# Last tokens' projections as unsplit float32 in four column tiles, with a reordered weight stream

**Trace summary.** How to read it: one execution, slowest core, us unless ns; L and a number is a source line. 1 busy time by engine, 2 the same in 40 slices (tenths; PEclk the granted TensorE clock), 3 DMA queues, 4 the chain that set the end, 5 groups by cost and what they waited for, 6 DMA issues and landing times.

```text
span 411.5 us, 6320 instructions; the slowest of 8 cores (406.9 to 411.5 us)
## 1 busy us (share of the span) xinstructions
PE 381.6 (93%) x2388; PEld 264.4 (64%) x2388; DVE 267.5 (65%) x579; ACT 161.5 (39%) x332; POOL 64.5 (16%) x68
## 2 busy tenths in 40 slices
PE   5889999889999999999799889999999999999982
PEld 2566888678888888777687777885454444446320
DVE  3955899887578566998967978856565134434202
ACT  3722545332262445676648536751243110111100
POOL 2420012216502150043800213000000000000000
PEclk9698999989999999999989969999999999999998
DMA  7993533033063204656646753655999899999981
GB/s 229 303 344 123 186 104 102 0 104 97 5 205 104 71 34 123 220 191 184 193 129 229 269 192 123 209 194 194 307 342 335 319 311 342 341 346 338 346 316 26
DMA packets 13323, 83.61 MB, mean 203 GB/s; under 512 B 1579, under 2 KB 1963, under 8 KB 3821
## 3 DMA queue, kind: packets, MB, share of 16 engines
q1 hardware_dynamic: 13293, 83.21, 60.6%
HBM read 82.94 MB, written 0.26 MB: 202 GB/s over the span
## 4 chain that ended last, share of the span: by engine, by line
PE 65%; DVE 23%; DMA 5%; ACT 3%; issue 2%; SPq 0%; DVEq 0%; ACTq 0%
PE acc L937 10%; PE acc L509 5%; PE gb L941 5%; DVE w_l L1339 4%; PE acc L455 4%; DVE w_l L1346 4%; PE acc L457 4%; PE acc L485 4%; PE acc L456 4%; PE acc L486 4%; PE acc L487 4%; DMA ring<-wstream_in 3%; PE gb L655 3%; PE gb L672 2%; DMA x_in<-xT_in 2%
## 5 line engine op out<-in xcount | busy, mean ns | idle before, releaser
L975 ACT CAST w_h<-ring 128x512 fp32r<-128x512 f32 x144 | 86.8, 619 | 85.5 <-PE acc L457 39.3
L1339 DVE TENSOR_TENSOR w_l<-ring,w_h 128x512 fp32r<-128x512 f32 x72 | 54.1, 751 | 18.8 <-ACT w_h L975 18.2
L1346 DVE TENSOR_TENSOR w_l<-ring,w_h 128x512 fp32r<-128x512 f32 x72 | 54.1, 752 | 12.7 <-ACT w_h L975 12.5
L455 PE MATMUL acc<-xg_h,w_h 128*128 128x512 f32 x112 | 47.6, 425 | 2.1 <-DVE w_l L1339 2.1
L485 PE MATMUL acc<-w_h,xw_h 128*128 128x512 f32 x96 | 44.5, 463 | 4.4 <-DVE w_l L1339 4.4
L937 PE MATMUL acc<-ring,r 128*32 128x512 f32 (+1 forms) x384 | 46.9, 560 | 0.0
L1295 POOL TENSOR_TENSOR olev<-lt,msk 128x256 f32<-128x256 f32 x24 | 24.5, 1027 | 131.1 <-DVE lt L1503 80.0
L457 PE MATMUL acc<-xg_h,w_l 128*128 128x512 f32 x112 | 44.9, 401 | 0.0
L456 PE MATMUL acc<-xg_l,w_h 128*128 128x512 f32 x112 | 44.6, 398 | 0.0
L486 PE MATMUL acc<-w_l,xw_h 128*128 128x512 f32 x96 | 39.3, 409 | 0.0
L487 PE MATMUL acc<-w_h,xw_l 128*128 128x512 f32 x96 | 39.0, 406 | 0.0
(11 more groups left out here) (319 smaller groups left out, 640.6 us busy)
## 6 DMA issues: line engine op xcount, KB each, us to landing
ring<-wstream_in SPq DMA_DIRECT2D x74, 1024.0 KB, 9.0
x_in<-xT_in SPq DMA_DIRECT2D x4, 512.0 KB, 8.2
ring<-wstream_in SPq DMA_DIRECT2D x2, 512.0 KB, 9.0
msk<-masks_in SPq DMA_DIRECT2D x1, 832.0 KB, 7.1
cst<-consts_in SPq DMA_DIRECT2D x1, 384.0 KB, 11.6
xres<-xres_in SPq DMA_DIRECT2D x1, 264.0 KB
amask<-amask_in SPq DMA_DIRECT2D x1, 256.0 KB, 21.5
gf<-gf_in SPq DMA_DIRECT2D x1, 256.0 KB, 11.0
```

The source lines that it names most:

```text
L455: pe.matmul(o, wh, xh, start=start, stop=False)
L975: act.copy(w_h[place(p)][:, piece_half(hf)], piece_raw(p, hf)).then_inc(sig["hi_ok"], 1)
L1339: dve.tensor_tensor(w_l[place(p)][:, c], piece_raw(p, 0), w_h[place(p)][:, c].bitcast(F32), ALU.subtract)\
L1346: dve.tensor_tensor(w_l[place(p)][:, c], piece_raw(p, 1), w_h[place(p)][:, c].bitcast(F32), ALU.subtract)\
```

**Starting point.**

| What | Before |
|---|---|
| Time of the profiled execution | 413.3 us |
| Its span on the slowest core (all: 406.9 to 411.5) | 411.5 us |
| Mean granted TensorE clock of that core | 0.966 |
| TensorE matmul busy | 381.6 us, 93% |
| VectorE busy | 267.5 us, 65% |
| ScalarE busy | 161.5 us, 39% |
| Bytes moved, mean rate | 83.61 MB, 203 GB/s |
| ScalarE's high parts (L975), 144 halves | 86.8 us |
| VectorE's low parts (L1339, L1346), 144 halves | 108.2 us |
| Branches, 279.7 to 300 us | 20.3 us, DMA share 0.88 |
| Output projection, 300 to 314 us | 14.0 us, DMA share 0.98 |
| Up projection, 314 to 380.6 us | 66.6 us, DMA share 0.97 |
| Down projection and end, 380.6 to 411.5 us | 30.9 us; TensorE idle for weights 1.7 us |

**Reference program.**

```python
def hybrid_mixer(xn, ...):
    proj = xn @ w_in            # q, k, v and z of the delta rule, b/c/h, q, k, v of attention, 3 gates of width D
    ...
    oa = gated_delta_rule(qa, ka, va, g, beta)
    oa = rmsnorm(oa, gdn_norm) * jax.nn.silu(z_a.reshape(hd))
    ya = oa.reshape(B, T, GDN_WIDTH) @ w_br_a
    yb = (b_gate * causal_dwconv(c_gate * h, conv_sc)) @ w_br_b
    oc = forgetting_attention(qc, kc, vc, logf)
    yc = oc.reshape(B, T, FOX_WIDTH) @ w_br_c
    ga, gb, gcg = jnp.split(jax.nn.sigmoid(gate_logits), 3, axis=-1)
    return (ga * ya + gb * yb + gcg * yc) @ w_o

def conv_glu_ffn(xn, w_up, conv_ffn, w_down):
    h = causal_dwconv(xn @ w_up, conv_ffn)
    gate, up = jnp.split(h, 2, axis=-1)
    return (jax.nn.silu(gate) * up) @ w_down

h = h + hybrid_mixer(rmsnorm(h, norm1_g), ...)
h = h + conv_glu_ffn(rmsnorm(h, norm2_g), ...)
return rmsnorm(h, norm_f)
```

**Patch.** The 12 narrow projections, the branches and w_o are computed in whole float32 straight from the stream, in four column tiles. The last 64 tokens ("own") lie in two tiles of 32 for each half of the columns (256 columns moving), the 32 tokens before them in one tile for each quarter (128 columns moving). Results lie as 128 partitions by 384 columns. Only the 16 units are still split. The projections q, fq and c run among the first eight units; chunk 0 gets b beside four units, chunk 1 four units, chunks 2 and 3 four narrow projections each. Steps are spread over the eight k-steps of each filler instead of four gaps of two. The stream ring has 8 buffers at first and 12 in the end; its order follows the use. Squares of the input move from GpSimd to ScalarE, warm-up matmuls go from 4 to 7, some parameters are reordered on the host.

```diff
-WARM = 4
-RING = 6
+WARM = 7
+RING = 8
+EARLY = [(G_K, 0), (G_K, 1), (G_Q, 0), (G_K, 2), (G_FQ, 0), (G_K, 3), (G_V, 0), (G_V, 1), (G_C, 0), (G_V, 2), (G_V, 3)]
+FILL = [[(G_B, 0)] + [(G_FK, h) for h in range(H)], [(G_FV, h) for h in range(H)],
+        [(G_H, 0), (G_Z, 0), (G_GATE, 0), (G_GATE + 1, 0)], [(G_GATE + j, 0) for j in range(2, 6)]]
-MORE = {2 * G_BR - 4: RING, 2 * G_O: RING + 1}
+BUF_ROWS, BUF_WH, BUF_WL, BUF_KV = range(RING, RING + 4)
+MORE = {24: BUF_WH, 25: BUF_WL, 34: BUF_ROWS, 36: BUF_KV, 37: BUF_KV + 1}
...
-            def moving(a, p, k, xh, xl):
-
-                split_ready(pe, p, k % 2)
-                o, c = acc[a % 2][0:xh.shape[2], :], piece_half(k % 2)
-                h, l = w_h[place(p)][:, c], w_l[place(p)][:, c]
-                pe.matmul(o, xh[:, k, :], h, start=k == 0, stop=False)
-                pe.matmul(o, xh[:, k, :], l, start=False, stop=False)
-                pe.matmul(o, xl[:, k, :], h, start=False, stop=k == KT - 1).then_inc(sig["w_used"], 1)
+            def tiled(o, x, own, halo, w, start, stop):
+
+                for j in range(4):
+                    t = own + j % 2 * HALF
+                    pe.matmul(o[HALF * j:HALF * (j + 1), 0:QRT], x[:, t:t + HALF], w[:, j // 2 * QRT:(j // 2 + 1) * QRT],
+                              start=start, stop=False)
+                for j in range(4):
+                    mm = pe.matmul(o[HALF * j:HALF * (j + 1), QRT:TILED], x[:, halo:halo + HALF], w[:, j * P:(j + 1) * P],
+                                   start=False, stop=stop)
+                return mm
...
-                    moving(a, PIECE0[a] + k // 2, k, xh, xl)
+                    q = ORDER.index((x[0], k // 4))
+                    if k % 4 == 0:
+                        landed(pe, q)
+                    c = k % 4 * GRP
+                    mm = tiled(bank_of(a), xw[:, k, :], HALF, 0, ring[BUFFER[q]][:, c:c + GRP], k == 0, k == KT - 1)
+                    if k % 4 == 3:
+                        mm.then_inc(sig["nar_used"], 1)
...
                 for k in range(H):
                     if gap and k == H - 1:
                         gap()
-                    mm = pe.matmul(acc[a % 2][:, :], src[:, k, :], ring[BUFFER[q]][:, k * GRP:(k + 1) * GRP],
-                                   start=k == 0, stop=k == H - 1)
+                    mm = tiled(acc[a % 2], src[:, k, :], P - OWN, HALF, ring[BUFFER[q]][:, k * GRP:(k + 1) * GRP], k == 0, k == H - 1)
...
-            for u in range(2 * H):
-                unit(u, u, early_gap(u), xg_ready if u == 0 else None, early_bank(u) if u < 2 else None)
+            for x in EARLY:
+                if x in UNITS:
+                    unit(x, early_gap(x), xg_ready if x == EARLY[0] else None)
+                else:
+                    narrow(x, early_gap(x))
...
+            dve.tensor_tensor(xw[:, :, :], x_in[:, :, T - XW:], prm[:, PRM["g1"]].unsqueeze(2).broadcast_to([P, KT, XW]), ALU.mult)\
+               .then_inc(sig["xw_ok"], 1)
```

More of the change, by code:

```diff
@@ L65 @@
 N_DN = -(-KF // KD)
[L66 to L89, removed]
-MORE = {2 * G_BR - 4: RING, 2 * G_O: RING + 1}
+QRT = GRP // 2
+TILED = QRT + P
+XW = OWN + HALF
+EARLY = [(G_K, 0), (G_K, 1), (G_Q, 0), (G_K, 2), (G_FQ, 0), (G_K, 3), (G_V, 0), (G_V, 1), (G_C, 0), (G_V, 2), (G_V, 3)]
+FILL = [[(G_B, 0)] + [(G_FK, h) for h in range(H)], [(G_FV, h) for h in range(H)],
+        [(G_H, 0), (G_Z, 0), (G_GATE, 0), (G_GATE + 1, 0)], [(G_GATE + j, 0) for j in range(2, 6)]]
+WITH_UNITS = (G_K, G_V, G_FK, G_FV)
+A = {}
+UNITS, NARROWS, ORDER = [], [], []
+for _g, _h in EARLY + [x for fill in FILL for x in fill]:
+    A[_g, _h] = len(A)
+    if _g in WITH_UNITS:
+        UNITS.append((_g, _h))
+        if _h % 2 == 0:
+            ORDER.append((_g, _h // 2))
+    else:
+        NARROWS.append(_g)
+        ORDER += [(_g, 0), (_g, 1)]
+A_BR = len(A)
+A_O = A_BR + 6
+Q_BR = len(ORDER)
+ORDER += [(G_BR + j, n) for j in range(3) for n in range(2)]
+Q_O = len(ORDER)
+ORDER += [(G_O + n, kh) for kh in range(2) for n in range(2)]
+Q_UP = len(ORDER)
+ORDER += [(G_UP + j // 2, j % 2) for j in range(2 * N_UP)]
+Q_DN = len(ORDER)
+ORDER += [(G_DN + j // 2, j % 2) for j in range(KF // 2)]
+HALVES = len(ORDER)
+PIECES = [(ORDER.index((g, h // 2)), h % 2 * KT * P) for g, h in UNITS]
+BUF_ROWS, BUF_WH, BUF_WL, BUF_KV = range(RING, RING + 4)
+MORE = {24: BUF_WH, 25: BUF_WL, 34: BUF_ROWS, 36: BUF_KV, 37: BUF_KV + 1}
+Q_LATE = 44
 BUFFER, BEFORE, _turn = [], [], [(s, None) for s in range(RING)]
@@ L131 @@
     "warm_ok": "zeros to warm up on", "v_chain": "VectorE's own: links of chains of small steps",
-    "xsq_pool": "squares by GpSimd", "xsq_act": "squares by ScalarE",
-    "xsum_pool": "first half's squares added", "xsum_ok": "all squares added to two tiles",
+    "xsq_act": "squares of two blocks of the input",
+    "xsum_ok": "squares added to four tiles",
     "rstat_mm": "column sums of squares", "diag_ok": "diagonal tiles of 1 / rms", "rown_mm": "row of 1 / rms", "xgh_ok": "high part of a block of input x gain", "xgl_ok": "its low part",
-    "xw_ok": "split input x gain, last chunk", "wsh_ok": "high part of the narrow weights", "ws2_ok": "their low part", "nar_mm": "narrow products, channel-major",
-    "nar_ok": "their copy", "rh_ok": "half of 1 / rms of the last chunk",
+    "xw_ok": "input x gain, last tokens", "ws2_ok": "high part of the narrow weights, then their low part", "nar_mm": "narrow products, channel-major",
+    "nar_ok": "their copy", "rh_ok": "1 / rms where the narrow projections' tokens lie, and half of it",
     "qy_ok": "last tap of a unit", "ones_ok": "ones as float32r",
@@ L139 @@
     "hi_ok": "high part of half a piece of weights", "lo0_ok": "low part of a piece's first half",
-    "lo1_ok": "low part of its second half", "w_used": "half a piece consumed", "br_mm": "half a branch's output complete",
+    "lo1_ok": "low part of its second half", "w_used": "half a piece consumed",
+    "nar_used": "half of a narrow projection's weights consumed", "br_mm": "half a branch's output complete",
     "qy_tap": "first tap of a unit", "qc_ok": "taps between, two per unit",
     "qth_ok": "tanh(y / 2)", "q_done": "2 silu(y)", "sq_done": "squares of k",
-    "small_mm": "narrow products, turned and both parts added", "colu_ok": "softplus arguments", "eb_done": "exp(-beta), then exp(-|u|)",
-    "abs_ok": "|u|", "ea_ok": "exp(a_log)", "colx": "log decays in token order", "gc_mm": "their sums within the chunk",
+    "small_mm": "narrow products, turned and both parts added", "colu_ok": "softplus arguments", "eb_done": "exp(-beta), |u|, exp(-|u|)",
+    "ea_ok": "exp(a_log)", "colx": "log decays in token order", "gc_mm": "their sums within the chunk",
     "gcc_ok": "those sums, then their exp", "stat_mm": "sums of squares of a head of k",
@@ L148 @@
     "prep_ok": "right sides of the rows", "rows_mm": "rows of cumulated decay and of beta / |k|",
-    "kd0_ok": "decay to the chunk's end, exponent", "kdx_ok": "its exp", "kd1_ok": "its exp / |k|", "dec_ok": "decay matrix", "kb_ok": "k beta / |k|",
+    "kd0_ok": "decay to the chunk's end, exponent", "kd1_ok": "its exp / |k|", "dec_ok": "exp of the decay to the chunk's end, then decay matrix", "kb_ok": "k beta / |k|",
     "kvt_mm": "k and v turned", "vb_ok": "beta v, token-major", "ktok_ok": "k decayed to the chunk's end",
@@ L161 @@
     "fqt_mm": "turned", "fqt_ok": "scaled copy",
-    "fc_ok": "forget tile of a head", "fcr_ok": "with the tiles before", "s_mm": "scores of a head", "msk_ok": "masked",
+    "fcr_ok": "forget tile of a head, then with the tiles before", "s_mm": "scores of a head", "msk_ok": "masked",
     "nmx_ok": "minus the row maximum", "exp_ok": "exp and row sum",
@@ L166 @@
     "sc2_ok": "two more", "bt_mm": "turned", "sc_ok": "short convolution's output",
-    "zth_ok": "tanh(z / 2)",
+    "zth_ok": "tanh(z / 2)", "zt_mm": "turned", "zt_ok": "its copy",
     "o_mm": "outputs from the state and from the chunk",
     "o3_ok": "divided by |q|", "osq_ok": "sums of their squares",
[L170 to L173, removed]
+    "oa_ok": "normed", "oat_mm": "turned", "oat_ok": "times gain and 2 silu(z)",
+    "mg_ok": "a half with two branches (once for each half), then with three", "mgt_mm": "four blocks turned", "mgt_ok": "their copy", "wo_mm": "half of the rows of w_o consumed for half of the columns",
+    "res_ok": "half of the columns of the residual", "rsq_ok": "sums of its squares, own tokens, then those before them", "rf_ok": "1 / rms of the residual",
+    "rt_mm": "four blocks of it turned", "r32_ok": "with the gain",
     "rsum_mm": "those sums where the up projection's rows lie", "up_mm": "half of the rows of w_up of a pair of groups consumed",
-    "uo_ok": "own tokens of a pair copied, normed", "uh_ok": "tokens before them copied, normed",
+    "uo_ok": "own tokens of a pair copied, normed, then the tokens before them",
```

(139 more changed lines are left out.)

465 lines of the change are left out of this document (227 added, 238 removed).

**After the run.** New time over old: 1.0087, so slower.

The kernel after takes 417.33 us against 412.82 us, a ratio of 1.0087 (95% interval 1.0055 to 1.0119): 0.9% slower, where 384 us were forecast. All ratios here are against the kernel before on the same chip. Executions in which one die ran at a lower granted clock are left out of them, so that the three-pass run, the run with two projections moved back and the run with the waits taken out each stand on a single execution, without an interval.

What follows compares the result with a forecast made beforehand. It took VectorE's and ScalarE's splitting to set the last two chunks' pace: 412.8 - 12 - 13 - 5 - 5 - 3 - 1.5 + 9 = 382 us, plus 2 us for uncovered chains: 384 us, between 373 and 397 us.

Steps and rivals of the forecast that it cites:

- A k-step of a projection goes from 0.71 to 0.65 us, the arithmetic is worth little: Last-tokens projections: a step falls from 0.71 to about 0.65 us; 96 projection steps give back 6 us.
- Chunks 2 and 3 go at the pace of the splitting: Last two chunks: VectorE and ScalarE stop splitting, four projections not five; about 44 us each, saving 12 and 13 us.
- The branches save 5 us: Branches: 24 steps go from 0.86 us for 512 columns to 0.65 us, 5 us.
- Chunk 1 loses a projection, 5 us: Chunk 1: one projection fewer among its filling, 5 us saved.
- The early units have room, three projections cost 9 us: Early units: three projections, 16 us of TensorE, add 9 us; its 62.9 us busy of 65.6 overstate the work.
- The output projection saves 3 us: Output projection: it no longer waits for splits, in all 3 us saved.
- The deeper stream takes 1.5 us of waits from the down projection: Down projection: the deeper stream takes away 1.5 us of waits.
- The time named for the other side, 418 us: Chunks: their chain, not filling, sets 45 to 58 us; 9.5 us saved, early units add up to 15; slower: 0.03.

Runs made afterwards that it cites:

- the three-pass run: Kernel after, but each k-step of the 12 projections is three float32r products on two fixed tiles, nothing split for them: 411.36 us, ratio 0.991 to the kernel before.

**Why the prediction was wrong.**

The kernel took 417.3 us where 384 us were forecast, 4.5 us more than before the change. The main cause: TensorE was already the limit nearly everywhere (in the four chunks before the change it waited 4.4 us in all for split weights), the new arithmetic costs it almost the same, and the change gave it new costs of its own. The runs show three of them. (1) TensorE pays 0.32 us whenever the steps of the delta rule or attention interrupt the column tiles, some 42 times. With the same columns streamed through the whole array, without tiles, the kernel took 11 us less. (2) The new order makes it wait for copies of two projections out of their banks among the early units, and for the turns of fv in chunk 1. With nearly all of these waits taken out and nothing else changed, 406.5 us were measured in a single execution beside 413.3 us of the kernel before, 10 us less than with them. (3) The sums of squares of the input take 16 products where they took 8. With 8, the kernel took 4 us less. A fourth stands in the traces only: pauses of 2.4 to 4.5 us on each core in the last branch and the output projection, whose cause is open. Against this stands what the change won: less work for VectorE and ScalarE, and a few us of arithmetic. When 72 copies and 72 subtractions were put back the kernel took 12 us more, but 6.9 us of these fell on chunk 0, which then took 4.5 us longer than it had taken before the change with the real splitting, so the change won less than 12 us by it.

Point by point:

- "A k-step of a projection goes from 0.71 to 0.65 us, the arithmetic is worth little" was right: the trace shows 0.65 to 0.67 us between steps in a row. What failed is that this price was taken from a stretch where tiled products follow each other. In each of the last two chunks whole-array steps lie between them 17 to 19 times, and there the last 128 columns hold TensorE for 0.33 us instead of 0.22 and the two following groups of four for 0.55 and 0.54 us instead of 0.44 and 0.45. The Trainium skill, page "TensorEngine Tiling (Array Packing)", section "Key Properties", says that changing the tiling mode drains TensorE. The traces agree, with 0.32 us for the way there and back.
- "Chunks 2 and 3 go at the pace of the splitting; without it and with one projection fewer they fall to 44 us each, 25 us less, and the branches save 5 us": 15.7 us of these 30 came. Chunk 2 fell from 55.5 to 47.2 us, chunk 3 with the branches from 73.7 to 66.3 us. The chunks alone gave 15.0 us, and 24.7 us in the run without column tiles, where chunk 2 took 42.2 us. So the length forecast was within reach, and the step that failed in it is the price of the interrupted tiles. The reason given for it was mostly wrong as well: in the kernel before, TensorE was busy for 51.4 of the 55.5 us of chunk 2 and for 45.2 of the 46.0 us of chunk 1, so 6.3 us of the 9.5 us between the two chunks were its own work, not a wait for VectorE.
- "The branches save 5 us": 0.7 us (22.0 to 21.3 us), though each step cost 0.65 us as forecast. A pause of 2.1 us and the lower clock behind it took most of the rest.
- "Chunk 1 loses a projection, 5 us": it lost 0.4 us. With four fillers in place of five, the turn of each unit of fv came one step behind its end, and TensorE waited 4.3 us for VectorE there. With the turn one step later the chunk took 41.5 us and not 45.6.
- "The early units have room, three projections cost 9 us": they cost 23.6 us, the largest single miss. That TensorE's 62.9 us busy of 65.6 overstated its work was an error: of the 68 us to the first chunk it was idle for only 4.9 us. The three projections are 16 us of TensorE, the sums of squares 3 us, and the rest is waits of 3.9 and 1.4 us for the two copies and the lower clock that followed each of them and the sums.
- "The output projection saves 3 us": nothing (12.9 us both times). Its 16 steps cost TensorE nearly the same (0.68 and 0.65 us each), the waits for its splits had been under 1 us, and the new pause takes 0.6 us on this core.
- "The deeper stream takes 1.5 us of waits from the down projection" was right: 1.7 us of waits for weights are gone, and the last stage went from 30.0 to 27.9 us.
- The time named for the other side, 418 us, was met, but not by its mechanism: the chunks did get shorter.

By stages, the forecast is short by 14.6 us in the early units, 14.3 us in the last two chunks with the branches, 4.6 us in chunk 1 and 3 us in the output projection; chunk 0 gave back 2.4 us that were not forecast. The parts found (11, 10 and 4 us, and 7 us more of early work than assumed) make 32 of the 33 us between forecast and result, but this is no proof. They were measured one at a time, whether they add up when removed together was not tried, and in the early units alone they come to more than was missing.

**What to carry to other kernels.**

Where TensorE is over 90% busy, first find out from the starts of its products how much of that is really free; taking work from engines beside it is worth about the waits that end on them, which the list of waits shows. Price a column-tiled product with its neighbours: interleaved with whole-array steps, each round costs 0.3 us, so tiled groups want to stand together. When work is reordered, every copy out of a bank and every turn that follows it must move too: here two misplaced copies and four turns cost 10 us of 417.

**What the runs showed of the hardware.**

Changing between four column tiles and the whole array costs 0.32 us for both ways, though 0.65 us per k-step in a row is the same with eight tiled products as with two of the whole array.

A wait of 3.9 us also costs clock. In the kernel after, TensorE ran split products 0.23 us apart up to 90.4 us, waited 3.9 us for the copy of c, and went on like this:

```profile
94.47 0.50 PE L466 MATMUL acc<-xg_h,w_h 128*128 128x512 f32 x1 [3.88 <-ACT c_tok L1059]
94.80 0.39 PE L467 MATMUL acc<-xg_l,w_h 128*128 128x512 f32 x1
95.03 0.42 PE L468 MATMUL acc<-xg_h,w_l 128*128 128x512 f32 x1
95.26 0.62 PE L466 MATMUL acc<-xg_h,w_h 128*128 128x512 f32 x1
95.68 0.63 PE L467 MATMUL acc<-xg_l,w_h 128*128 128x512 f32 x1
```

After the first three products the starts lie 0.42 to 0.43 us apart, the lower of the two levels (1.2 GHz), until about 98.7 us: some 1.6 us lost on top of the wait. The Trainium skill, page "TensorE: Matmul & The Clock Gate", section "Why this matters for your kernels", advises against longer idle gaps between bursts of products, since throughput drops behind them; the trace agrees for this gap of 3.9 us.

Two shorter waits of 1.4 us differ. In the kernel after, the one for fq came behind a group of products of a single column (62.14 to 63.1 us), and the starts behind it lay 0.43 us apart from 65.0 to 67.6 us. With the waits taken out of the schedule, the one left for c (87.8 to 89.2 us) came behind products of 512 columns, and those behind it started 0.23 us apart, the full rate. One-column products were followed by the lower clock without any wait, too, in the kernel after:

```profile
24.75 4.77 PE L538 MATMUL fb<-cst,x_sq 128*128 128x1 f32 x32
29.38 0.77 PE L466 MATMUL gb<-xg_h,w_h 128*128 128x512 f32 x1
29.95 0.63 PE L467 MATMUL gb<-xg_l,w_h 128*128 128x512 f32 x1
```

The 16 sums of squares (32 records) took 4.6 us, and the products of 512 columns behind them started 0.43 us apart; with 8 sums, 1.7 us long, those behind them started 0.23 us apart. That is a part of the 4 us which the smaller sums gave back.
